# Feed-forward first products: high and low halves of the activations as one 512-column operand, added at eviction

## What was changed

The high part hTh moves behind the low part hTl in memory, so that one access with two segments (hTx) reads both. A high weight tile is then multiplied once by 512 columns [low | high] instead of twice by 256; the low weight tile is still multiplied by the 256 high columns and added to the high half. Each of the two groups of a half step fills a PSUM bank of its own (4 banks in place of 2), and what was one sum is now two halves of a bank: ACT copies the low half to SBUF (gup or hsum), DVE adds the other half to it, and the convolution, or the squared ReLU (now one DVE operation, max and multiply), reads the sum. The first half step of a part keeps its old products. The squares for the mlp norms move on ACT from ahead of the mlp to its second chunk.

```diff
-        hTl = over("hTl", "arena", 16384, [P, KT, T])
+        hTx = over("hTx", "arena", 16384, [P, 2, NAR - 16384])
+        hTl, hTh = (hTx[:, i, 0:KT * T].rearrange("p (k t) -> p k t", k=KT) for i in range(2))
-        hTh = over("hTh", "hT", 0, [P, KT, T])
...
+        hsum = xnflat[:, 512:1024].rearrange("p (j t) -> p j t", j=2)
+        gup = xnflat[:, 1536:2048].rearrange("p (j t) -> p j t", j=2)
...
                 def first(ch, half):
-                        o = ps[:, 4 + half, j * T:(j + 1) * T]
+                        o = ps[:, 4 + 2 * half + j, :]
                         for k in range(KT):
-                            mm(o, Ah[:, half, k * T + j * P:k * T + j * P + P], hTh[:, k, :],
-                               start=(k == 0), stop=False)
-                        for k in range(KT):
-                            mm(o, Ah[:, half, k * T + j * P:k * T + j * P + P], hTl[:, k, :],
-                               start=False, stop=False)
+                            mm(o.rearrange("p (i t) -> p i t", i=2),
+                               Ah[:, half, k * T + j * P:k * T + j * P + P],
+                               hTx[:, :, k * T:(k + 1) * T], start=(k == 0), stop=False)
                         for k in range(KT):
-                            last = mm(o, Al[:, half, k * T + j * P:k * T + j * P + P], hTh[:, k, :],
-                                      start=False, stop=(k == KT - 1))
+                            last = mm(o[:, T:2 * T], Al[:, half, k * T + j * P:k * T + j * P + P],
+                                      hTh[:, k, :], start=False, stop=(k == KT - 1))
...
             # ACT, ffn, step
                     for half in range(2):
+                        start = isinstance(ch, int) and ch + half == 0
+                        if not start or not gelu:
+                            act.wait_ge(f1_rdy, n)
+                            if not start:
+                                act.wait_ge(h_rdy, n - 1)
+                            nc.scalar.copy(gup if gelu else hsum, ps[:, 0:2, 0:T] if start else
+                                           ps[:, 4 + 2 * half:6 + 2 * half, 0:T]).then_inc(lo_rdy, 1)
                         if not last:
                             round_a(w, ch + 1, 1 - par, half)
                         if last and half and then is not None:
                             round_slot(a_at[then], 0)
                         if gelu:
                             act.wait_ge(gc_rdy, n)
                             A_(ge[:, half, :], gc[:, half, :], ACT.Gelu_apprx_tanh
                                ).then_inc(ge_rdy, 1)
-                        else:
-                            act.wait_ge(f1_rdy, n)
-                            act.wait_ge(h_rdy, n + -2)
-                            ...
-                                A_(rl[:, half, :], ps[:, 4 + half, :], ACT.Relu).then_inc(ge_rdy, 1)
...
+                    if norm_name and isinstance(ch, int) and ch == 1:
+                        late_norm(norm_name)
...
             ffn_start("mlp0", 1)
-            late_norm("nm0")
-            ffn("mlp0", False, "sin")
+            ffn("mlp0", False, "sin", "nm0")
...
             # DVE, ffn
+                def sums(ch, half, out):
+                    dve.wait_ge(lo_rdy, lo_at(ch, half))
+                    b = 4 + 2 * half
+                    V.tensor_tensor(out, ps[:, b:b + 2, T:2 * T], out, ALU.add).then_inc(hs_rdy, 1)
+                    dve.wait_ge(hs_rdy, n)
...
                 def conv(ch, half):
-                    dve.wait_ge(f1_rdy, ch * 2 + (2 * g0 + half + 1))
+                    if start:
+                        dve.wait_ge(f1_rdy, 2 * g0 + 1)
+                    else:
+                        sums(ch, half, gup)
...
                 def step(ch, par):
                     for half in range(2):
                         if last and half and then is not None:
                             rest_slot(a_at[then], 0)
                         if layer is not None:
                             conv(ch, half)
                         if not last:
                             rest_a(w, ch + 1, 1 - par, half)
...
-                            V.tensor_tensor(ht, rl[:, half, :], rl[:, half, :], ALU.mult
-                                            ).then_inc(ht_rdy, 1)
+                            if start:
+                                dve.wait_ge(lo_rdy, lo_at(0, 0))
+                            else:
+                                sums(ch, half, hsum)
+                            V.scalar_tensor_tensor(ht.rearrange("p (j t) -> p j t", j=2), hsum, 0.0, hsum,
+                                                   ALU.max, ALU.mult).then_inc(ht_rdy, 1)
```

More of the change, by code:

```diff
@@ L107, in program @@
         x = sb("x", [P, NT, D])
+        NAR = 21632
+        arena = sb("arena", [P, NAR])
         hT = sb("hT", [P, KT, T])
@@ L117, in program @@
         gt = sb("gt", [P, 4 * 64])
-        NAR = 21632
-        arena = sb("arena", [P, NAR])
         Ah = over("Ah", "arena", 0, [P, 2, 2048])
@@ L198, in program @@
         h_rdy = sem("h_rdy")
+        hs_rdy = sem("hs_rdy")
+        lo_rdy = sem("lo_rdy")
         xs_rdy = sem("xs_rdy")
@@ L472, in program @@
         ge = xnflat[:, 1024:1536].rearrange("p (g n) -> p g n", g=2)
-        rl = xnflat[:, 512:1536].rearrange("p (g n) -> p g n", g=2)
+        junk = xnflat[:, 1024:2048]
         c = Carve()
@@ L1548, in late_norm @@
                     act.wait_ge(x_done, x_at(NI[name] - 1, t))
-                    ins = A_(xn[:, t, :], x[:, t, :], ACT.Square, accum_out=st[:, t:t + 1])
+                    ins = A_(xn[:, t, :] if LATE[name] else junk, x[:, t, :], ACT.Square,
+                             accum_out=st[:, t:t + 1])
                     if LATE[name] == 0:
@@ L1641, in ffn_start, with ffn @@
                 round_a(w, 0, 0, half)
-            def ffn(w, gelu, then=None):
+            def ffn(w, gelu, then=None, norm_name=None):
                 g0 = G0[w]
@@ L2058, in _ @@
             ffn_start("mlp1", 1)
-            late_norm("nm1")
-            ffn("mlp1", False)
+            ffn("mlp1", False, None, "nm1")
         @block.gpsimd
@@ L2270, in ffn, with lo_at @@
                 rest_b(w, 0, 0, 0)
+                def lo_at(ch, half):
+                    return ch * 2 + (2 * g0 + half + 1 - min(INST.index(w) + (layer is not None), 2))
+                def sums(ch, half, out):
+                    dve.wait_ge(lo_rdy, lo_at(ch, half))
+                    b = 4 + 2 * half
+                    n = ch * 2 + (2 * g0 + half - INST.index(w))
+                    V.tensor_tensor(out, ps[:, b:b + 2, T:2 * T], out, ALU.add).then_inc(hs_rdy, 1)
+                    dve.wait_ge(hs_rdy, n)
                 def conv(ch, half):
@@ L2276, in conv @@
                     start = isinstance(ch, int) and ch + half == 0
-                    gate, o = ps[:, 0 if start else 4 + half, 0:T], gc[:, half, :]
+                    gate, o = ps[:, 0, 0:T] if start else gup[:, 0, :], gc[:, half, :]
                     n = ch * 4 + (4 * g0 + 2 * half + 1)
-                    dve.wait_ge(f1_rdy, ch * 2 + (2 * g0 + half + 1))
+                    if start:
+                        dve.wait_ge(f1_rdy, 2 * g0 + 1)
+                    else:
+                        sums(ch, half, gup)
                     V.tensor_scalar(o, gate, colx(cw, f + 2 * F), colx(cb, f), ALU.mult, ALU.add
@@ L2299, in step @@
                         m = ch * 4 + (4 * g0 + 2 * half + 1)
-                        dve.wait_ge(ge_rdy, n)
+                        start = isinstance(ch, int) and ch + half == 0
+                        if layer is not None:
+                            dve.wait_ge(ge_rdy, n)
                         if not isinstance(ch, int) or n >= 2:
@@ L2304, in step @@
                             wid = 2 * T
-                            V.tensor_tensor(ht, rl[:, half, :], rl[:, half, :], ALU.mult
-                                            ).then_inc(ht_rdy, 1)
+                            if start:
[4 more added lines that the diff above has]
+                                                   ALU.max, ALU.mult).then_inc(ht_rdy, 1)
                         else:
                             wid = T
-                            start = isinstance(ch, int) and ch + half == 0
-                            up = ps[:, 1, 0:T] if start else ps[:, 4 + half, T:2 * T]
+                            up = ps[:, 1, 0:T] if start else gup[:, 1, :]
                             V.tensor_tensor(ht[:, 0:T], ge[:, half, :], up, ALU.mult
```

## The computation

```python
def conv_ffn(x, w_in, conv_w, conv_b, w_out):        # layers 0 and 1: D_FF = 2816
    gate, up = jnp.split(x @ w_in, 2, axis=-1)
    gp = jnp.pad(gate, ((0, 0), (CONV_W - 1, 0), (0, 0)))
    gc = conv_b
    for j in range(CONV_W):                          # CONV_W = 3
        gc = gc + gp[:, j:j + T, :] * conv_w[j]
    return (jax.nn.gelu(gc) * up) @ w_out

def sq_relu_mlp(h, w1, w2):                          # layers 2 and 3: width 4096
    u = jax.nn.relu(h @ w1)
    return (u * u) @ w2
...
x = x + rmsnorm(conv_ffn(rmsnorm(x, g2), ...), g3)   # first block
x = x + sq_relu_mlp(rms_norm(x, norm_mlp[i]), w1, w2)  # second block
```

## The kernel as it stood

| what | value |
|---|---|
| median of 3 runs (lowest to highest) | 1446.06 us (1445.91 to 1447.65) |
| the profiled execution, its time | 1446.83 us |
| span of that execution | 1444.8 us |
| PE busy, share of the span | 97% |
| DVE busy | 65% |
| ACT busy | 44% |
| chain that ended last, share in PE | 88% |
| of it: second products, line 903 | 20.1% |
| of it: first products, lines 881, 884, 889 | 9.4%, 9.5%, 9.4% |
| first products of each of those three lines | 1152 |
| DVE, idle before the first convolution operation (line 2280) | 79.2 us in 44 |
| DVE, one operation on 128x512 in an mlp (line 2305) | 0.68 us |
| DVE, one convolution operation on 128x256 (line 2280) | 0.54 us |

### Profiler output for the unedited kernel

One profiled execution on the slowest core, in us unless ns is written; L12 is line 12 of the kernel. 1 busy time (PEld: TensorE's weight loads), 2 busy tenths in 40 slices (PEclk: granted clock), 3 DMA queues, 4 the chain that ended last, 5 costly groups with the idle time before them and its releaser, 6 DMA issues.

```text
span 1444.8 us, 22272 instructions
## 1 busy us (share of the span) xinstructions
PE 1396.4 (97%) x8796; PEld 1233.8 (85%) x8796; DVE 933.9 (65%) x1658; ACT 629.1 (44%) x944; POOL 52.1 (4%) x43
## 2 busy tenths in 40 slices
PE   7999999999999899999999999999999999999998
PEld 5886999789999798899999788789998688889997
DVE  5386467677767676577767678665554677565554
ACT  2232222364344556554333557554332668444331
POOL 1002000000000002000000000000000042000000
PEclk9999999999999898999999999999999999999999
DMA  6423101275553232365565252486441413365610
GB/s 229 172 89 117 59 2 59 73 237 187 174 191 132 103 102 92 127 200 188 176 199 173 66 199 89 140 314 231 177 172 59 154 59 117 147 252 185 218 73 29
DMA packets 110798, 208.14 MB, mean 144 GB/s; under 512 B 3808, under 2 KB 53088, under 8 KB 110208
## 3 DMA queue, kind: packets, MB, share of 16 engines
q1 hardware_dynamic: 110720, 207.06, 41.1%
HBM read 205.99 MB, written 1.05 MB: 143 GB/s over the span
## 4 chain that ended last, share of the span: by engine, by line
PE 88%; ACT 5%; DVE 5%; issue 1%; DMA 0%; SPq 0%; DVEq 0%; ACTq 0%
PE ps L903 20%; PE ps L799 12%; PE ps L884 9%; PE ps L889 9%; PE ps L881 9%; PE ps L1118 4%; PE ps L939 3%; PE ps L950 2%; PE ps L1235 2%; PE ps L1219 1%; PE ps L1278 1%; PE ps L862 1%; PE ps L1292 1%; PE ps L1389 1%; PE ps L1474 1%
## 5 line engine op out<-in xcount | busy, mean ns | idle before, releaser
L1626 ACT CAST Ah<-ringA 128x2048 fp32r<-128x2048 f32 x76 | 145.1, 1909 | 275.4 <-PE ps L889 258.4
L2254 DVE TENSOR_TENSOR Al<-ringA,Ah 128x2048 fp32r<-128x2048 f32 x76 | 174.2, 2292 | 98.6 <-ACT Ah L1626 98.4
L2261 DVE TENSOR_TENSOR Bl<-ringB,Bh 128x1024 fp32r<-128x1024 f32 (+1 forms) x76 | 127.0, 1671 | 52.6 <-ACT Bh L1635 52.5
L884 PE MATMUL ps<-hTl,Ah 128*128 128x256 f32 x1152 | 160.4, 281 | 0.0
L889 PE MATMUL ps<-hTh,Al 128*128 128x256 f32 x1152 | 159.9, 281 | 0.0
L881 PE MATMUL ps<-hTh,Ah 128*128 128x256 f32 x1152 | 159.7, 281 | 0.0
L1635 ACT CAST Bh<-ringB 128x1024 fp32r<-128x1024 f32 (+1 forms) x76 | 107.4, 1413 | 113.1 <-PE ps L903 112.8
L881 PEld LDWEIGHTS ps<-hTh,Ah 128*128 128x128 f32 x1152 | 151.0, 188 | 5.3
L884 PEld LDWEIGHTS ps<-hTl,Ah 128*128 128x128 f32 x1152 | 147.2, 189 | 0.0
L889 PEld LDWEIGHTS ps<-hTh,Al 128*128 128x128 f32 x1152 | 146.2, 189 | 0.0
L903 PE MATMUL ps<-Bh,hidh 128*128 128x512 f32 x432 | 135.1, 394 | 8.1 <-issue 6.6
(11 more groups left out here) (410 smaller groups left out, 2178.0 us busy)
## 6 DMA issues: line engine op xcount, KB each, us to landing
ringA<-in_ffn_w_in SPq DMA_DIRECT2D x44, 1024.0 KB, 7.5
ringA<-in_mlp_w SPq DMA_DIRECT2D x32, 1024.0 KB, 7.5
ringB<-in_mlp_w SPq DMA_DIRECT2D x32, 1024.0 KB, 6.9
ringB<-in_ffn_w_out SPq DMA_DIRECT2D x44, 512.0 KB, 4.1
ringA<-in_diff_w_in SPq DMA_DIRECT2D x12, 1024.0 KB, 6.7
ringA<-in_dsa_w_in SPq DMA_DIRECT2D x8, 1024.0 KB, 6.2
ringA<-in_w_k SPq DMA_DIRECT2D x4, 1024.0 KB, 8.5
ringA<-in_w_r SPq DMA_DIRECT2D x4, 1024.0 KB, 6.3
```

Of the source, the lines that this page charges most:

```text
L884: mm(o, Ah[:, half, k * T + j * P:k * T + j * P + P], hTl[:, k, :], start=False, stop=False)
L1626: nc.scalar.copy(a_split(w, Ah, half), a_half(w, ap, half)).then_inc(ah_rdy, 1)
L2254: V.tensor_tensor(a_split(w, Al, half), a_half(w, (a_at[w] + par) % 2, half), a_split(w, Ah, half).bitcast(F32), ALU.subtract).then_inc(al ...
L2261: V.tensor_tensor(Bl[:, half, 0:n], ringB[:, (G0[w] + par) % 2, half * n:(half + 1) * n], Bh[:, half, 0:n].bitcast(F32), ALU.subtract).the ...
```

## A guess before measuring

The prediction took PE to set the time inside the feed-forward parts. From 1446 us it took 10.5 for wide products, added 9 for late ends and took 1.8 at the mlp starts: about 1443 us, range 1438.0 to 1448.5.

## Timing with the edit

Change in run time: +0.31%.

The changed kernel took 1450.65 us (median of 8 runs, 1449.42 to 1455.87) beside 1446.54 us of the kernel before (8 runs, 1445.91 to 1447.80): ratio 1.0031, 95% interval 1.0020 to 1.0042. It is slower by 0.3%, about 4 us. Its profiled execution took 1449.42 us, with a span of 1447.3 us.

A forecast was written before the change was run, and what follows sets the result against it.

The forecast's parts named there:

- the price of the late ends: Ends of ffn0, ffn1 and mlp0: later hidden activations delay PE, 9 us in all.
- Two narrow products at 237.5 ns become one wide one at 227.5 ns: Steady feed-forward part, bound by PE: 1152 such pairs give back up to 11.5 us, counted as 10.5.
- Copy and addition hide behind PE in the steady part: Steady half steps: ACT copy (0.58 us) and DVE addition (about 0.7 us) add no time.
- The ends come later by 1.3, 5.4 and 2.2 us: Ends of ffn0, ffn1, mlp0: exposed copy and sum, plus rounding and subtraction now ahead in the latter two; 9 us.
- 0.9 us back at the start of each mlp: Start of both mlps: squares leave ACT's queue, the new copy takes part back; about 0.9 us twice, 1.8 us.
- The way in which the forecast could miss: Steady part: wide product costs two narrow ones, no gain, late ends remain, 1453 us; any slower result had chance 0.14.

## Afterwards

### Why the prediction was wrong

The forecast was 1443 us, 3 us faster; measured were 1450.65 us, 4 us slower than before. The step that failed is the price of the late ends, the places where a feed-forward part ends and PE, with nothing else to go on with, waits for the last hidden activations: they were priced by PE's waits alone, 9 us, with every product behind a wait at the duration it has in the steady part. **The main cause of the measured loss is that TensorE's clock falls to 1.2 GHz behind those waits, so that the last second products cost up to twice as much.** With unread products put into the waits of the changed kernel, and nothing else altered, it took 1439.60 us, 11 us less, and the granted clock was 1.00 at the four places where the changed kernel had 0.57 to 0.83 (the ends of ffn0, ffn1 and mlp0 and the start of mlp0). Between the two profiled executions these four places give back 6.9 us of 9.2, so the clock alone is more than the 4 us of the loss. The three ends together cost 13.8 us where the forecast had 9. The waits behind which the clock falls come in the main from the order of the work on ACT and DVE: with the order restored the kernel took 1439.66 us.

The differences of the starts of the same pieces in the chains of waits, by stretch, show where it went (us against the kernel before, profiled executions; the row of the other stages is what is left of the span):

| stretch | changed | changed, PE kept busy | forecast |
|---|---|---|---|
| the loops of the four parts | -8.1 | -8.1 | -10.5 |
| ends of ffn0, ffn1, mlp0 | +13.8 (2.6, 7.3, 3.9) | +8.3 (1.0, 5.0, 2.2) | +9 (1.3, 5.4, 2.2) |
| starts of the mlps, with the projection ahead | -0.8 | -3.7 | -1.8 |
| all other stages | -2.4 | -3.2 | 0 |
| span | +2.5 | -6.7 | -3.3 |

Point by point:

- *Two narrow products at 237.5 ns become one wide one at 227.5 ns.* Right in kind, a little too large: the loops gave 7.8 ns a pair, 9 us over all half steps (8.1 of it in the row of the loops, the rest at the ends), where 10.5 was counted (11.5 at the most). With the wide product alone undone the kernel took 1461.37 us, 11 us more. The Trainium skill ("TensorE: Matmul & The Clock Gate", "Back-to-back issue gap") gives the isolated gap of one product at the upper clock as its columns at 2.4 GHz and 2.5 ns more; by that a pair would save 2.5 ns, an estimate of 2.9 us for 1152 of them. The trace disagrees: 256 columns took 118.7 ns, 12 ns over the 106.7 of their columns at 2.4 GHz, and a half step gave 7.8 ns a pair.
- *Copy and addition hide behind PE in the steady part.* Right: the half steps are PE's products without a gap, 8.31 and 11.02 us.
- *The ends come later by 1.3, 5.4 and 2.2 us, because copy and sum come on top and, in ffn1 and mlp0, rounding and subtraction of the next stage's first weight slot now stand ahead of the sum.* The waits came as forecast: with the clock held up the ends cost 1.0, 5.0 and 2.2 us more than in the kernel before. The order is what makes the large one: with the rounding put back ahead of the copy the wait at the end of ffn1 fell from 6.01 to 2.00 us, that at the end of mlp0 went, and the kernel took 1439.66 us, faster than before; with the late rounding alone put into the kernel before, that one took 1455.77 us, 8 us more than without it.
- *What was left out: the lower clock.* Behind the waits of 2.00, 6.01 and 2.00 us at the ends of ffn0, ffn1 and mlp0 the last 12, 12 and 24 products took 4.60, 5.47 and 7.33 us in place of 2.75, 2.75 and 5.46. At the start of mlp0 the 24 products behind a wait of 2.09 us took 7.33 us. The kernel before has a little of this too, 7.29 us for such 24 at the start of mlp1. The forecast took its durations from the steady part, where products run at the upper level only. By the Trainium skill (the same page, "What's actually happening") the gate of the clock is released by activity and sits low without it; the rows agree as far as 425 ns a product behind the empty wait of 6.01 us and 229 ns behind the filled one go.
- *0.9 us back at the start of each mlp, as the squares leave ACT's queue.* Not seen in the time of the changed kernel. At mlp0 PE's wait did fall, from 2.79 to 2.09 us, but the products behind it ran at the lower clock; at mlp1 it rose to 3.60 us. The squares left ACT, but the rounding that followed them then waited 1.40 and 2.90 us for its transfer. That transfer is issued as the projection ahead of the mlp ends, and landed 7.6 and 9.1 us later; in the kernel before the squares hid this. Why it took longer at mlp1 stays open; with PE kept busy the wait there was 2.26 us.
- *The way in which the forecast could miss, as it named it,* was that the wide product costs as much as two narrow ones, with the late ends left, 1453 us. The time landed near it, by another road: the wide product paid.

With both flaws taken out, order and empty waits, the same wide products made a kernel of 1433.54 us, 13 us below the one before. The loss lay in what stands around the products.

### What to carry to other kernels

When a change lengthens an eviction or inserts a wait on an in-order engine, look at the last pass of the loop, where the following stage's preparation shares the queues: what ran in the shadow of the matmuls may slide behind them, and here that alone cost 6 us. Price a new wait of TensorE as the wait plus the work behind it at the lower clock, as long as rows show that both levels occur; here the late ends cost 8.3 us at the full clock, and the lower clock at four places 6.9 us more. A wait that can't be removed can be filled with unread products, sized to be shorter than the wait by a duration read from the trace.

### What the runs showed of the hardware that was not expected

The same wait doesn't always lower the clock. Behind 2.00 us at the end of ffn0 the kernel with the order restored fell to some 425 ns a product after its first six, and behind the same 2.00 us at the end of ffn1 it stayed at 229. In the kernel before, 2.79 us at the start of mlp0 left the clock up, and 2.79 us at the start of mlp1 was followed by 24 products in 7.29 us. Nor does the longer wait always cost more: at the start of mlp1 the changed kernel waited 3.60 us and made its 24 products in 5.72 us, and the one with the order restored waited 3.44 us and took 8.53 us. What decides it was not found. The spread of the times fits this, though it was not traced run by run: the changed kernel's eight runs lie between 1449.42 us (mean granted clock 0.987) and 1455.87 us (0.981), those with PE kept busy between 1439.03 and 1440.05 us (0.994 in each).

Products of stages that the change doesn't touch became faster: 96 products of 512 columns in the output projection ahead of mlp0 took 22.42 us before and 22.04 in the changed kernel, and a block of 72 ahead of ffn1 16.89 and 16.62. Every run with the new memory layout shows 16.60 to 16.62 there, the run with the old layout and the late rounding 16.90. That the layout is the cause was not tested.
